# A hybrid layer on 8 cores: an eleventh expert buffer, whole f32 rows, later x tiles, and the overflow passes in the middle

## What was changed

- An eleventh weight buffer lies in two parts, at O_QO and behind buffer 7; the list of the 20 experts loaded straight from f32 is altered (9, 11 and 25 for 10, 12 and 24), and expert 9's weights load behind the gate matmuls.
- f32 loads in the expert stage take whole rows in one DMA instead of two halves (buffer 9 in its two parts).
- The two overflow passes stand at places 16 and 17; their weights load at passes 6 and 7.
- Two conversions leave the gate: one goes into the rotary stage, one to the end of attention.
- x tiles 4 to 7 wait for the fourth modulation weight load (before: the third), tiles 8 to 13 for the query weights (before: the fourth modulation load), all on SyncE.

```diff
@@ -148,17 +148,20 @@
...
-        DIRECT = (0, 1, 2, 3, 4, 5, 10, 12, 13, 15, 16, 18, 20, 21, 23, 24, 26, 28, 29, 31)
+        DIRECT = (0, 1, 2, 3, 4, 5, 9, 11, 13, 15, 16, 18, 20, 21, 23, 25, 26, 28, 29, 31)
         PRE = [s for s in range(NE) if s not in DIRECT]
         assert len(PRE) == NPC
-        SEQ = list(range(NE)) + list(range(NE, NE + NST))
+        SEQ = list(range(16)) + list(range(NE, NE + NST)) + list(range(16, NE))
         NS = NE + NST
-        NPIECE_W = 2
-        NB = 10
+        NB = 11
+        SPLIT = (9,)
         BF = [s in PRE for s in SEQ]
...
+        def wparts(b):
+            return ((0, 4), (4, 6)) if b in SPLIT else ((0, 6),)
+
         def wx_ready(p):
-            n = sum((NPIECE_W if 5 < SEQ[q] < NE and not BF[q] else 1) for q in range(p % NB, p + 1, NB) if BF[q] == BF[p])
+            n = sum(len(wparts(p % NB)) for q in range(p % NB, p + 1, NB) if BF[q] == BF[p])
             return (d_wb if BF[p] else d_wx)[p % NB], 16 * n
...
@@ -328,8 +331,6 @@
...
                     row = sq = t
-                if i in (12, 21):
-                    yield "pc", i
                 if i in DX_AT:
...
@@ -349,37 +350,46 @@
...
-        O_WX = [O_E, O_KV, O_HT, O_HT + 12288, O_MT, O_MT + 12288, O_HT + 24576, O_WS, O_MD + 4096, O_PB]
+        O_WX = [O_E, O_KV, O_HT, O_HT + 12288, O_MT, O_MT + 12288, O_HT + 24576, O_WS, O_MD + 4096, O_QO, O_PB]
+        O_WD = [O_WS + 12288 if b == 9 else o + 8192 for b, o in enumerate(O_WX)]
         assert NB == len(O_WX)
-        wx = [rg(o, 6144) for o in O_WX]
...
         def wup_v(s):
-            return wx[s][:, 0:4096].rearrange("p (k n) -> p k n", n=512)
+            return rg(O_WX[s], 4096).rearrange("p (k n) -> p k n", n=512)
...
         def wdn_v(s):
-            return wx[s][:, 4096:6144].rearrange("p (f n) -> p f n", n=1024)
+            return rg(O_WD[s], 2048).rearrange("p (f n) -> p f n", n=1024)
+
+        def wx(b, a0, a1):
+            return rg(O_WD[b], 2048) if (a0, a1) == (4, 6) else rg(O_WX[b], (a1 - a0) * 1024)
+
+        def w_f32(x, a0, a1):
+            return wmoe_d[expert_of(x) * 128:expert_of(x) * 128 + 128, a0 * 1024:a1 * 1024]
+
+        def w_conv(x, a0, a1):
+            r0 = expert_of(x) * 768
+            return wc16_d[r0:r0 + 768, 0:1024].rearrange("(p a) n -> p a n", a=6)[:, a0:a1, :]
+
+        def wxa(b, a0, a1):
+            return wx(b, a0, a1).rearrange("p (a n) -> p a n", n=1024)
...
         NY = len(yb)
-        FG = rg(O_QO, 1024, F32)
+        FG = rg(O_UC + 12288, 1024, F32)
         TB = (0, 1); UB = (2, 3); DB = (4, 5, 6, 7)
...
                 LOADS_AT.setdefault((j - NB) * 28 // (NS - 1 - NB), []).append(j)
-        OV_AT = {24: (32,), 27: (33,)}
-        assert SEQ[32] == NE and SEQ[33] == NE + 1
-        PIECES_AT = {}
+        OV_AT = {6: (16,), 7: (17,)}
+        assert SEQ[16] == NE and SEQ[17] == NE + 1
+        F32_AT = {}
         for j in range(NB, NS):
             if SEQ[j] not in PRE and SEQ[j] < NE:
-                for i in range(NPIECE_W):
-                    s0 = j - NB + 1 + i
-                    while s0 in PIECES_AT:
-                        s0 += 1
-                    PIECES_AT.setdefault(s0, []).append((j, i))
+                F32_AT.setdefault(j - NB + 1, []).append(j)
...
@@ -714,12 +724,6 @@
...
             e.activation(out=scb[:, :, :].rearrange("p k s -> p (k s)"), in_=ccs[:], func=AF.Silu).then_inc(a_scb, 1)
-            def x_load(t):
-                e.dma_start(out=xs[t], in_=x_d[t * 128:(t + 1) * 128, :]).then_inc(d_x[t // 2], 16)
-
-            e.wait_ge(d_ws[2], 16)
-            x_load(5)
-            x_load(7)
...
@@ -747,9 +751,6 @@
...
             stats(0, 1)
-            e.wait_ge(d_ms, 16)
-            for t in (9, 11, 13):
-                x_load(t)
             e.wait_ge(v_pre, 2)
...
@@ -1332,7 +1332,9 @@
...
             m2_load(0)
-            e.wait_ge(p_rp, 12)
+            e.wait_ge(p_rp, 11)
+            precast(1)
+            e.wait_ge(p_rp, 16)
             precast(1)
...
@@ -1373,7 +1375,7 @@
...
                     win_load(3, W_GB0)
-                if i in (1, 4, 7, 10, 13, 17, 20, 23):
+                if i in (1, 4, 7, 10, 13, 17, 20, 23, 26):
                     precast(1)
...
@@ -1403,6 +1403,9 @@
...
                     m2_load(7)
+                    e.wait_ge(d_xw[4], xw_done(10))
+                    e.wait_ge(d_xw[5], xw_done(11))
+                    direct(9)
                 elif what == "row" and arg == 15:
...
@@ -1463,13 +1466,13 @@
...
                     e.wait_ge(p_dn, 4 * (j - NB) + 4)
-                    e.indirect_dma_start(out=wx[j % NB], out_offset=None, in_=wmoe_d,
+                    e.indirect_dma_start(out=wx(j % NB, 0, 6), out_offset=None, in_=wmoe_d,
                                          in_offset=bass.IndirectOffsetOnAxis(ap=ovt[:, (x - NE) * 3:(x - NE) * 3 + 1], axis=0),
                                          bounds_check=bound[NE * 128 - 1], oob_is_err=False).then_inc(d_wx[j % NB], 16)
-                for j, i in PIECES_AT.get(s, ()):
-                    r0 = expert_of(SEQ[j]) * 128
+                for j in F32_AT.get(s, ()):
                     e.wait_ge(p_dn, 4 * (j - NB) + 4)
-                    e.dma_start(out=wx[j % NB][:, i * 3072:(i + 1) * 3072], in_=wmoe_d[r0:r0 + 128, i * 3072:(i + 1) * 3072]).then_inc(d_wx[j % NB], 16)
+                    for a0, a1 in wparts(j % NB):
+                        e.dma_start(out=wx(j % NB, a0, a1), in_=w_f32(SEQ[j], a0, a1)).then_inc(d_wx[j % NB], 16)
                 scatter(s)
...
@@ -1481,11 +1484,11 @@
...
                 x_load(t)
-            e.wait_ge(d_ws[2], 16)
-            x_load(4)
-            x_load(6)
             e.wait_ge(d_ms, 16)
-            for t in (8, 10, 12):
+            for t in range(4, 8):
+                x_load(t)
+            e.wait_ge(d_ws[0], 32)
+            for t in range(8, 14):
                 x_load(t)
...
@@ -1564,7 +1567,7 @@
...
                 e.wait_ge(d_hr[i], 64)
-            converted(9)
+            converted(10)
             e.wait_ge(p_md, md_m2(7))
...
```

More of the change, by code:

```diff
@@ L129, in build_program @@
         d_hr = [sem("d_hr%d" % i) for i in range(4)]
-        d_wx = [sem("d_wx%d" % i) for i in range(10)]
-        d_wb = [sem("d_wb%d" % i) for i in range(10)]
+        d_wx = [sem("d_wx%d" % i) for i in range(11)]
+        d_wb = [sem("d_wb%d" % i) for i in range(11)]
         d_xg = [sem("d_xg%d" % i) for i in range(3)]
@@ L389, in idx_col @@
             return lov[:, c:c + 1], lov[:, c + 1:c + 2].bitcast(F32)
-        xf = [rg(O_QO + 4096 + i * 4096, 1024, F32) for i in range(16)]
+        xf = [rg(O_MT + i * 4096, 1024, F32) for i in range(16)]
         junk2 = rg(O_HT, 1024)
@@ L868, in act_front @@
                         i = PRE.index(SEQ[p])
-                        r0 = expert_of(SEQ[p]) * 768
                         e.wait_ge(d_pc[i % 8], 16 * (i // 8 + 1))
-                        e.dma_start(out=wx[p].rearrange("p (a n) -> p a n", a=6), in_=wc16_d[r0:r0 + 768, 0:1024].rearrange("(p a) n -> p a n", a=6)).then_inc(d_wb[p], 16)
+                        e.dma_start(out=wxa(p, 0, 6), in_=w_conv(SEQ[p], 0, 6)).then_inc(d_wb[p], 16)
                 elif what == "rt" and arg[1] == 1:
@@ L1304, in direct @@
             def direct(p):
-                r0 = expert_of(p) * 128
-                e.dma_start(out=wx[p], in_=wmoe_d[r0:r0 + 128, :]).then_inc(d_wx[p], 16)
+                for a0, a1 in wparts(p):
+                    e.dma_start(out=wx(p, a0, a1), in_=w_f32(p, a0, a1)).then_inc(d_wx[p], 16)
             def win_load(i, w):
@@ L1383, in pool_front @@
             for what, arg in behind_gate():
-                if what == "pc":
-                    precast(1)
-                elif what == "dx":
+                if what == "dx":
                     if arg == 2:
@@ L1554, in converted @@
                 i = PRE.index(x)
-                r0 = expert_of(x) * 128
                 e.wait_ge(d_pc[i % 8], 16 * (i // 8 + 1))
-                e.dma_start(out=wx[b].rearrange("p (a n) -> p a n", a=6), in_=wc16_d[r0 * 6:r0 * 6 + 768, 0:1024].rearrange("(p a) n -> p a n", a=6)).then_inc(d_wb[b], 16)
+                for a0, a1 in wparts(b):
+                    e.dma_start(out=wxa(b, a0, a1), in_=w_conv(x, a0, a1)).then_inc(d_wb[b], 16)
             e.wait_ge(p_wo, 32)
@@ L1605, in rest @@
                     c = j * 3
-                    up(g.indirect_dma_start(out=wx[0], out_offset=None, in_=wmoe_d, in_offset=bass.IndirectOffsetOnAxis(ap=ovt[:, c:c + 1], axis=0),
+                    up(g.indirect_dma_start(out=wx(0, 0, 6), out_offset=None, in_=wmoe_d, in_offset=bass.IndirectOffsetOnAxis(ap=ovt[:, c:c + 1], axis=0),
                                             bounds_check=bound[NE * 128 - 1], oob_is_err=False), q0, 16)
```

## The computation

```python
mod = (silu(c) @ w_ada + b_ada)                      # 6 vectors: shift, scale, gate, twice
h = modulate(rmsnorm(x, norm1_g), sh1, sc1)
b, cg, xin, q, k, v, ga, gb = split_in(h @ w_in)
ya = short_conv_branch(b, cg, xin, w_conv, b_conv, w_a)
yb = window_attention(rope(q), rope(k), v, k_ctx, v_ctx, sink) @ w_b
x = x + g1 * ((sigmoid(ga) * ya + sigmoid(gb) * yb) @ w_o)
h = modulate(rmsnorm(x, norm2_g), sh2, sc2)
# mixture of experts: best of 4 groups, best 2 of its 8 experts, gated by their probabilities
for e in range(32):
    a, u = split(h @ w_up[e], 2)                     # w_up[e]: 1024 x 512
    y += combine[:, e] * ((silu(a) * u) @ w_down[e]) # w_down[e]: 256 x 1024
out = rmsnorm(x + g2 * y, final_g)
```

## The kernel as it stood

| | before |
|---|---|
| three runs | 1032.1, 1056.94, 1024.1 us; median 1032.1 |
| profiled execution | 1023.08 us, span 1021.5 us on its slowest core |
| cores of that execution | 988.3 to 1021.5 us, granted clock 0.873 to 0.890 |
| busy: PE, DVE, ACT, POOL | 722.6, 535.8, 372.5, 350.8 us |
| f32 weights to SBUF, halves of 768 KB | 28 issues, median 27.4 us to landing |
| f32 weights to SBUF, whole, 1536 KB | 6 issues, median 22.4 us |
| conversions in HBM, 1536 KB | 12 issues, median 21.3 us |

### One profiled run, no edit

How to read it: one execution, slowest core, us unless ns; L and a number is a source line. 1 busy time by engine, 2 the same in 40 slices (tenths; PEclk the granted TensorE clock), 3 DMA queues, 4 the chain that set the end, 5 groups by cost and what they waited for, 6 DMA issues and landing times. The chain is left out here.

```text
span 1021.5 us, 15664 instructions; the slowest of 8 cores (988.3 to 1021.5 us)
## 1 busy us (share of the span) xinstructions
PE 722.6 (71%) x5100; PEld 424.7 (42%) x5100; DVE 535.8 (52%) x1042; ACT 372.5 (36%) x694; POOL 350.8 (34%) x341
## 2 busy tenths in 40 slices
PE   0368899999999979999564337774877657586300
PEld 0234444445555534446342125553555445354200
DVE  0247856548888886445345534552544435453353
ACT  0365533236767622445354122221222212122072
POOL 5000000015555410111404537744555557543300
PEclk9999999999999989999878658987888879787755
DMA  9995799589999867889998447999999998997299
GB/s 178 217 250 99 124 156 172 107 109 109 109 134 127 97 115 234 167 217 162 163 272 177 151 160 149 190 189 207 199 181 200 203 212 164 189 182 146 31 313 346
DMA packets 61620, 176.41 MB, mean 173 GB/s; under 512 B 15319, under 2 KB 15831, under 8 KB 57056
## 3 DMA queue, kind: packets, MB, share of 16 engines
q0 software_dynamic: 34864, 102.51, 64.5%
q1 hardware_dynamic: 24464, 68.46, 20.9%
q10 hardware_dynamic: 2208, 4.38, 1.4%
HBM read 223.64 MB, written 76.05 MB: 293 GB/s over the span
## 5 line engine op out<-in xcount | busy, mean ns | idle before, releaser
L397 PE MATMUL ps<-s_B 128*128 128x512 bf16 (+1 forms) x968 | 210.3, 367 | 1.1 <-DVE s_B L1021 0.9
L1444 POOL DMA_INDIRECT acc_rows<-s_B,s_slst x64 | 102.0, 1594 | 132.9 <-DVE s_B L1267 123.4
L684 PE MATMUL ps<-s_B 128*128 128x256 bf16 x1088 | 129.9, 280 | 5.7 <-issue 3.4
L397 PEld LDWEIGHTS ps<-s_B 128*128 128x128 bf16 x968 | 90.8, 98 | 97.9 <-issue 10.5
L684 PEld LDWEIGHTS ps<-s_B 128*128 128x128 bf16 x1088 | 108.2, 100 | 32.6 <-issue 15.4
L894 ACT ACTIVATE s_B<-ps,s_B,s_A 128x256 bf16<-128x256 bf16 x136 | 65.7, 564 | 150.8 <-PE ps L670 129.1
L670 PE MATMUL ps<-s_identb,s_B 128*128 128x128 bf16 x544 | 46.7, 252 | 98.2 <-DMA s_B<-h_rows,s_slst 95.5
L817 ACT ACTIVATE s_B<-ps 128x512 bf16<-128x512 f32 (+1 forms) x184 | 84.4, 536 | 70.5 <-PE ps L538 70.5
L1242 DVE TENSOR_SCALAR s_B<-ps,s_A,s_B 128x256 bf16<-128x256 bf16 x136 | 46.5, 406 | 106.7 <-PE ps L670 104.7
L699 PE MATMUL ps<-s_B 128*128 128x512 bf16 x272 | 83.3, 461 | 16.6 <-DVE s_B L1250 16.3
L1365 POOL TENSOR_TENSOR s_B<-s_B,s_m 128x512 bf16<-128x512 bf16 x60 | 67.9, 1150 | 70.9 <-ACT s_B L817 70.9
(11 more groups left out here) (181 smaller groups left out, 973.9 us busy)
## 6 DMA issues: line engine op xcount, KB each, us to landing
s_B<-wmoe POOLq DMA_DIRECT2D x28, 768.0 KB, 27.4
w_cast<-wmoe POOLq DMA_DIRECT2D x12, 1536.0 KB, 21.3
s_B<-w_cast SPq DMA_DIRECT2D x11, 1536.0 KB, 26.0
s_B<-x SPq DMA_DIRECT2D x27, 512.0 KB, 12.5
s_B<-wada POOLq DMA_DIRECT2D x12, 1024.0 KB, 24.3
s_B<-wmoe POOLq DMA_DIRECT2D x6, 1536.0 KB, 22.4
s_B<-win POOLq DMA_DIRECT2D x8, 1024.0 KB, 13.3
acc_rows<-s_B SPq DMA_DIRECT2D x16, 512.0 KB, 12.4
```

The lines of the kernel that those rows point to most:

```text
L397: ins = e.matmul(out, lhsT=w[:, k, c0:c0 + n], rhs=x(k), start=k == 0, stop=k == 7)
L684: ins = e.matmul(ps[UB[q]][:, j * 256:(j + 1) * 256], lhsT=wup_v(b)[:, k, c0:c0 + 128], rhs=xgT[s % 2][:, k, :], start=k == 0, stop=k == 7)
L1444: e.indirect_dma_start(out=acc_d, out_offset=bass.IndirectOffsetOnAxis(ap=idx_col(SEQ[p], h)[0], axis=0), in_=yb[p % NY][h], in_offset=Non ...
```

## On the chip

About level: a run takes 0.5% more time than it did.

| | before | after |
|---|---|---|
| median of 20 runs each, us | 1029.4 | 1031.81 |
| profiled execution: time, span of its slowest core, us | 1023.08, 1021.5 | 1031.2, 1029.6 |

The ratio after to before is 1.005, 95% interval 1.0027 to 1.0072: the change costs about 5 us, where 12 us less were forecast.

What follows compares the result with a forecast made beforehand. In the expert stage, token-row gathers queued with f32 weight loads on full DMA engines, so bytes, not TensorE, set the pace. Terms -8 + 2 - 8 + 5 - 4 + 2 - 1 = -12 us gave 1017 us, range 1000 to 1034.

Steps and rivals of the forecast that it cites:

- The forecast gain, 16 us in the expert stage and at its end: Expert stage and end: about 8 us from one weight load less, about 8 us from the overflow scatters' waits going.
- the stage with its end was forecast at -11 us: Expert stage and end: -8 for one load less, -8 for the last scatters' waits, +5 for waiting scatters in the middle.
- the lists +2: Before the first expert pass: loading expert 9 at the gate's end may delay the slot lists by 2 us.
- everything ahead of the last slot scatter -3: Start and gate: -4 for earlier weights, +2 for third-group statistics waiting on x tiles, -1 for conversions leaving the gate.
- Bytes set the pace, one load less is worth 8 us.: Expert stage: DMA full from 640 to 880 us; taking out expert 9's 1.57 MB at 194 GB/s saves about 8 us.
- The lists may come 2 us later.: End of the gate: expert 9's load there may delay the slot lists before the first pass by 2 us.
- The tail scatters' waits are worth 8 us.: Last two passes: overflow scatters wait 4.46 and 3.51 us for the one before; ordinary passes last save about 8 us.
- The waiting scatters in the middle cost 5 us.: Places 16 to 21: scatters wait for predecessors in a full queue, gathers stand behind; backlog hides part, 5 us lost.
- the forecast's own rival: Mid-stage: six waiting scatters each land some 10 us late behind a 1.5 MB load, gathers slip; about 1045 us.
- The start gains 4 us and may lose 2.: Start: reordered x tiles bring modulation and query weights 4 us earlier; third-group statistics may wait for tiles 8 to 11, 2 us.
- The conversions are worth 1 us.: Gate: the conversions taken from it free DMA there, a gain of 1 us.

## Looking back

### Why the prediction was wrong

The forecast was 1017 us in a range of 1000 to 1034, from a sum of -12 us; the ratio 1.005 (1.0027 to 1.0072) is about +5 us. The median, 1031.81 us, lies in the range, the direction is wrong.

**The main cause.** The forecast gain, 16 us in the expert stage and at its end, did not come: what the change takes from the DMA engines there comes back as idle time. The loss is mostly that the slot lists, on which the stage waits, arrive 6 us later. Averaged over the cores the engines were busy 314.5 us in the stage instead of 324.4, and idle 58.2 us instead of 46.9; the stage stayed as long, 372.7 against 371.2 us. Of the 8.6 us by which the read-back starts later in these profiles, 6.1 lie between the last slot scatter and the first gather, and 5.3 of those in one 64 KB load of the lists, which took 8.3 us to land instead of 3.0.

Two runs carry this. With the eleventh buffer alone, all else as before, the kernel took 1.0004 times the time before (0.9949 to 1.006): busy 6.4 us less, the stage 2.6 us shorter, its start 6.1 us later. And with the changed kernel's load of expert 9 and its moved conversions both put back, the list load took 4.2 us and the kernel 0.9944 times the time before (0.9888 to 1.0001), where the changed kernel on the same chip took 1.0076 (1.0023 to 1.0129). So it is shown that the buffer brings no gain by itself and that the two placements cost time. That drop of 1.3% is more than the 3 to 4 us by which the lists came earlier; where the rest lies is not shown.

Against the sum, up to the read-back: the stage with its end was forecast at -11 us and measured +1.4, the lists +2 and +6.1, everything ahead of the last slot scatter -3 and +1.1. The largest miss is in the stage.

**"Bytes set the pace, one load less is worth 8 us."** This was the step that failed. The busy time did fall by 9.9 us, though not for the reason given: only 1.0 MB less was moved in the stage and not 1.57, since loads that were issued late, converted experts above all, reach into it; and part of the 9.9 us is that a row of weights kept the engines busy for less time, 1225 ns whole where its two halves took 643 ns each before. But a share near 1 in the middle of a stage prices a byte only if the engines are full all through it and the stage's length follows their work. They were not full before either: there is a hole behind the first gathers (share 0.27 from 600 to 620 us, 0.25 after) and the end runs at 0.52 from 925 to 960 us. With the change the share falls to 0.87 and 0.89 between 760 and 880 us besides, and in the last passes PE sets the pace (0.70 from 925 to 960 us). With the overflow passes put back at the end, the idle time ahead of the last 80 us fell by 8.4 us; with the loads cut in halves again, by 6.5 us. In neither profile was the stage shorter, as busy time rose by 6.8 and 9.7 us. What holds the stage near 372 us, whatever the order of its loads (368.6 to 378.9 us in ten profiles), stays open.

The trace offers a candidate that no run tested. GpSimd issues the gather of a place only behind the scatter of the place four before it, so four passes cannot take less than one gather's landing and one pass up to its scatter. On core 3 of the changed kernel, the scatter of place 8, then gather, first transpose and scatter of place 12, and the gather of place 16:

```profile
697.35 1.55 POOL L1447 DMA_INDIRECT acc_rows<-s_B,s_slst  x1 [0.27 <-issue]
699.17 1.09 POOL L1432 DMA_INDIRECT s_B<-h_rows,s_slst  x1 [0.27 <-issue]
...
736.42 1.86 PE L680 MATMUL ps<-s_identb,s_B 128*128 128x128 bf16 x16 [6.75 <-DMA s_B<-h_rows,s_slst]
...
748.90 1.62 POOL L1447 DMA_INDIRECT acc_rows<-s_B,s_slst  x1 [0.27 <-issue]
...
752.60 1.09 POOL L1432 DMA_INDIRECT s_B<-h_rows,s_lov  x1 [0.27 <-issue]
```

In 17 of the 21 passes from place 5 to place 25 of this core, PE starts within 0.5 us of the landing of its gather, which comes 5 to 37 us after the issue. If this loop sets the pace, weight bytes count only as far as they delay gathers, and a scatter that waits counts as well: from the first transpose of a pass to its scatter it was 19.6 us on average with the change, 16.1 before and with the overflow passes last. A run that issues the gathers further ahead would decide it.

**"The lists may come 2 us later."** Mis-sized: the distance from the last slot scatter to the first gather went from 9.7 to 15.8 us. Moving the load of expert 9 away alone left it at 14.8, putting the conversions back alone at 16.8, and both together gave 11.8 us. So it is a crowd, not one load: with either placement the list load still has large loads beside it. On core 3 the row writes land late, SyncE then issues three converted experts at once, and the list load behind them takes 8.4 instead of 2.4 us. That the moved conversions act through a quicker gate is the likely way and not shown. With both placements back the kernel was faster than the changed one beyond the intervals; that it then beats the kernel before is not quite shown (up to 1.0001). The Trainium skill, DMA: Bandwidth & Descriptors, section on queues, rings and completion order, says that each DMA engine takes packets in turn from the queues that have work. The trace agrees as far as it goes: the list load, on ScalarE's queue, landed 8.4 us after its issue, ahead of the third expert, which SyncE had issued 8.4 us before it and which landed 10.9 us after it.

**"The tail scatters' waits are worth 8 us."** Double counting. The waits of 4.46 and 3.51 us lay mostly under passes that ran meanwhile. From the last transposes to the read-back it was 24.1 us before and is 23.3 now, 24.0 with the overflow passes put last again: the two waits were worth 0.8 us. The last scatters are issued 3.2 us less late against the transposes, but the read-back begins 11.5 us behind the last of them instead of 9.1.

**"The waiting scatters in the middle cost 5 us."** The mechanism is right and the size of the local loss was far too small: GpSimd stood 49.4 us in these waits (8.4 us in the two at the end before), and from place 20 to place 25 it was 73.5 us, 53.2 us with the overflow passes last. Whole loads are part of it: with halves the waits were 32.5 us and the stretch 57.7 us. That is the forecast's own rival, scatters that land late behind a whole load; but the later passes take nearly all of it back, 171.2 us from place 16 to place 33 against 169.6 with the overflow passes last, so that its 1045 us did not come.

**"The start gains 4 us and may lose 2."** The gain was 3.5 us at the first rotary matmul and 9.8 us where PE has the query weights (59.42 to 49.65 us on core 3), and the loss was all of it: the third group's statistics wait for x tiles, ScalarE holds PE up for 8.8 us, and the rotary stage ends 0.5 us later than before.

**"The conversions are worth 1 us."** Attention starts 6.2 us later, and attention and the gate give 4.5 us back: 321.2 instead of 325.7 us from the first scores to the last output projection. The delay is the second conversion in the rotary stage: attention starts at 223.6 to 224.5 us in three profiles with it (the change, and the change with the overflow passes last or with expert 9 late), at 217.4 to 218.8 us in three without (before, the buffer alone, the change with the conversions back).

### What to carry to other kernels

A share near 1 over some windows of a stage does not price the work taken out of it: look at the holes in the other windows (its start, serialised scatters, last passes at another engine's pace) and at whether the length of the stage follows at all, before a term goes into the sum. A wait read from the timeline of a side engine is worth only what reaches past the passes running beside it. Before a load is added where a stage ends, look at what small transfer the next stage starts with; here a 64 KB list load had up to three loads of 1.5 MB beside it. And count how far ahead a gather is issued before bytes are called the limit.

### What the runs showed of the hardware

Busy time of the DMA engines is not bytes alone: a packet of f32 weights of one size, 12,288 bytes as written, took 1225 ns on average in the expert stage with the change, 1275 ns with the overflow passes last, and 1215 ns in the second profile of the change; as two packets of 6,144 bytes the same row took 1286 to 1308 ns in the four profiles with halves. Chip, size and how full the queues are were not separated. And on core 3 a 64 KB load took 2.4 us to land beside two loads of 1536 KB issued 10 us ahead on another engine's queue, but 8.4 us beside three issued 8.4 to 9.7 us ahead.
